# An overflow branch that is not taken: two nested TensorE loops written out as one loop with a long body

### Which function is being tuned?

```python
def moe(h, router_w, router_bias, w_gate, w_up, w_down):
    Bsz, T, D = h.shape                                   # T = 264 tokens, D = 1024
    t = h.reshape(Bsz * T, D)
    ...                                                   # router: top 2 of 16, within the best group of 4
    gate = jnp.sum(jax.nn.one_hot(idx, N_EXPERTS, dtype=jnp.float32) * wk[..., None], axis=1)
    a = jax.nn.silu(jnp.einsum('td,edf->tef', t, w_gate)) * jnp.einsum('td,edf->tef', t, w_up)
    a = a * gate.astype(a.dtype)[..., None]
    return jnp.einsum('tef,efd->td', a, w_down).reshape(Bsz, T, D)
```

### What was edited?

Only TensorE's side of the branch is rewritten. Before, one loop of 32 turns (two halves of 16 experts) held an inner loop over 4 rounds, with 16 products in its body, and an inner loop over 8 rounds, with 4. Now one loop of 16 turns holds both halves and all 12 rounds of each, written out: 2 x (4 x 16 + 8 x 4) = 192 products in the program where there were 20. The wait for emptied banks moves from ahead of each round to behind it, and a semaphore's value to wait for is the turn times a constant plus a count kept while the program is built. The flag is read and the branch decided as before.

```diff
                 with pe.If(many):
-                    with pe.Fori(0, 2 * NE) as h:
-
-                        with pe.Fori(0, 4) as r:
-
-                            pe.wait_ge(m["x"], h + 1)
-                            pe.wait_ge(m["evac"], h * 12 + (r + 1))
-                            pe.wait_ge(m["piece"], h * 384 + (r * 32 + 32))
-                            for b_ in range(2):
-                                for k in range(C):
-                                    i = pe.matmul(pj[b_][:, 0:P], piece[:, b_, k, :], xe[:, k, :],
-                                                  start=(k == 0), stop=(k == C - 1))
-                            i.then_inc(m["done"], 1)
-                        with pe.Fori(0, 8) as r:
-
-                            pe.wait_ge(m["evac"], h * 12 + (r + 5))
-                            pe.wait_ge(m["piece"], h * 384 + (r * 32 + 160))
-                            for k in range(FB):
-                                i = pe.matmul(pj[0][:, 0:P], piece[:, k // 2, k % 2, :], aT_more[:, k, :],
-                                              start=(k == 0), stop=(k == FB - 1))
-                            i.then_inc(m["done"], 1)
-                    pe.wait_ge(m["evac"], 24 * NE + 1)
+                    x, p_, ev = Tally(m["x"]), Tally(m["piece"]), Tally(m["evac"])
+                    ev.add()
+                    with turns(pe, NE, {x: 2, p_: 32 * 24, ev: 24}):
+                        for half in range(2):
+
+                            pe.wait_ge(m["x"], x.add())
+                            for rnd in range(12):
+
+                                pe.wait_ge(m["piece"], p_.add(32))
+                                if rnd < 4:
+                                    for b_ in range(2):
+                                        for k in range(C):
+                                            i = pe.matmul(pj[b_][:, 0:P], piece[:, b_, k, :], xe[:, k, :],
+                                                          start=(k == 0), stop=(k == C - 1))
+                                else:
+                                    for k in range(FB):
+                                        i = pe.matmul(pj[0][:, 0:P], piece[:, k // 2, k % 2, :], aT_more[:, k, :],
+                                                      start=(k == 0), stop=(k == FB - 1))
+                                i.then_inc(m["done"], 1)
+                                pe.wait_ge(m["evac"], ev.add())
                 with pe.Else():
                     pe.nop()
```

### Where does the old version spend its time?

How to read it: one execution, slowest core, us unless ns; L and a number is a source line. 1 busy time by engine, 2 the same in 40 slices (tenths; PEclk the granted TensorE clock), 3 DMA queues, 4 the chain that set the end, 5 groups by cost and what they waited for, 6 DMA issues and landing times.

```text
span 1413.1 us, 19549 instructions
## 1 busy us (share of the span) xinstructions
PE 1215.4 (86%) x7278; PEld 927.7 (66%) x7278; DVE 817.1 (58%) x1073; ACT 525.8 (37%) x629; POOL 100.3 (7%) x46
## 2 busy tenths in 40 slices
PE   5897967899999999899776788675779999999995
PEld 2785736688888887698532333235576888888874
DVE  1436455466655564645567667746675556665555
ACT  1432214555555552443011111123255555555421
POOL 0200001000000000000043223300000000000000
PEclk8799978999999999999855565577979999999998
DMA  9939055699999969723844687891728999999600
GB/s 339 370 118 384 2 206 211 247 393 360 334 338 347 339 214 373 260 74 122 305 138 152 209 297 268 298 358 59 257 101 283 346 334 341 337 336 340 227 11 32
DMA packets 143711, 355.29 MB, mean 251 GB/s; under 512 B 4706, under 2 KB 4899, under 8 KB 143652
## 3 DMA queue, kind: packets, MB, share of 16 engines
q1 hardware_dynamic: 142388, 350.91, 69.4%
q0 software_dynamic: 1264, 3.59, 0.8%
HBM read 351.20 MB, written 3.28 MB: 251 GB/s over the span
## 4 chain that ended last, share of the span: by engine, by line
PE 78%; DVE 13%; issue 4%; ACT 2%; DMA 2%; SPq 1%; ACTq 0%; DVEq 0%
PE gu L650 25%; PE pj L669 16%; PE pj L404 15%; PE tb L438 5%; PE gu L471 3%; PE tb L435 2%; PE pj L874 2%; DVE tokB L1928 2%; PE gu L844 2%; PE gu L843 2%; PE pj L505 2%; PE pj L832 2%; DMA wring<-in_ada_w 2%; DVE wring L1922 1%; PE pj L415 1%
## 5 line engine op out<-in xcount | busy, mean ns | idle before, releaser
L1753 DVE TENSOR_TENSOR wlo<-wring,whi 128x2048 fp32r<-128x2048 f32 x128 | 289.7, 2288 | 130.2 <-ACT whi L1285 130.2
L1285 ACT ACTIVATE whi<-wring 128x2048 fp32r<-128x2048 f32 x128 | 244.2, 1914 | 173.3 <-PE gu L650 137.5
L669 PEld LDWEIGHTS pj<-tokB,wring 128*128 128x128 f32 x2048 | 233.4, 192 | 5.2 <-issue 1.7
L669 PE MATMUL pj<-tokB,wring 128*128 128x96 f32 x2048 | 233.1, 275 | 1.4 <-issue 1.4
L650 PE MATMUL gu<-whi,xhi 128*96 128x512 f32 x512 | 207.1, 405 | 9.7 <-DVE xlo L1780 9.7
L650 PE MATMUL gu<-wlo,xhi 128*96 128x512 f32 x512 | 204.7, 400 | 0.0
L650 PE MATMUL gu<-whi,xlo 128*96 128x512 f32 x512 | 203.1, 397 | 0.0
L1175 ACT ACTIVATE reg<-pj 128x264 f32<-128x264 f32 (+2 forms) x152 | 69.0, 455 | 303.8 <-PE pj L669 154.6
L650 PEld LDWEIGHTS gu<-whi,xhi 128*96 128x96 f32 x512 | 84.2, 164 | 46.6 <-DVE xlo L1780 7.5
L650 PEld LDWEIGHTS gu<-whi,xlo 128*96 128x96 f32 x512 | 83.9, 164 | 37.3
L650 PEld LDWEIGHTS gu<-wlo,xhi 128*96 128x96 f32 x512 | 84.0, 164 | 33.3
(11 more groups left out here) (309 smaller groups left out, 1842.5 us busy)
## 6 DMA issues: line engine op xcount, KB each, us to landing
wring<-in_moe_w_gate SPq DMA_DIRECT2D x32, 2048.0 KB, 9.1
wring<-in_moe_w_up SPq DMA_DIRECT2D x32, 2048.0 KB, 10.2
wring<-in_moe_w_down SPq DMA_DIRECT2D x32, 2048.0 KB, 8.6
wring<-in_ada_w SPq DMA_DIRECT2D x24, 2048.0 KB, 15.7
wring<-in_cache_k SPq DMA_DIRECT2D x64, 512.0 KB, 5.1
wring<-in_cache_v SPq DMA_DIRECT2D x64, 512.0 KB, 4.9
wring<-in_a_w_in SPq DMA_DIRECT2D x4, 2048.0 KB, 24.7
wring<-in_a_w_out SPq DMA_DIRECT2D x2, 2048.0 KB, 16.4
```

The source lines that it names most:

```text
L669: m = pe.matmul(bank[:, i * WIN:(i + 1) * WIN], w[:, k, f * P:(f + 1) * P], aT[:, k, :], start=(k == 0), stop=(k == FB - 1))
L1285: act.activation(whi[q], quarter(wring, q, s), ACT.Copy).then_inc(hi_ready, 1)
L1753: dve.tensor_tensor(quarter(wlo, q, s), quarter(wring, q, s), whi[q].bitcast(F32), ALU.subtract).then_inc(lo_ready, 1)
```

### How long did it take before?

| | |
|---|---|
| time, median of 3 runs | 1414.97 us (1413.27 to 1415.23) |
| the profiled execution's own time | 1414.97 us |
| its span | 1413.1 us |
| TensorE matmul busy | 1215.4 us (86%), 7278 instructions |
| TensorE weight loads | 927.7 us (66%), 7278 instructions |
| VectorE busy | 817.1 us (58%) |
| ScalarE busy | 525.8 us (37%) |
| share of the chain that ended last | TensorE 78%, VectorE 13%, "issue" 4% |

### What was expected?

The prediction took TensorE to be on the path at both layers' branches, with an instruction fetch of 1.5 to 2 us each, 3 to 4 us in series: 1415.0 + 3.5 = 1418.5 us, range 1413.5 to 1424.

### Faster or slower?

New time over old: 1.0069, so slower.

The changed kernel takes 1424.95 us, the median of four runs (1423.40 to 1425.75), against 1415.10 us (1413.27 to 1416.20) for the kernel before on the same chip: a ratio of 1.0069, 95% interval 1.0052 to 1.0087. It is 9.85 us slower by the medians, 0.7%. The profiled execution has a span of 1421.9 us against 1413.1.

What follows compares the result with a forecast made beforehand.

Steps and rivals of the forecast that it cites:

- the branch's own work does not matter: Overflow branch, both layers: not taken, so no rewritten product runs and no moved wait is met; no time from these.
- the target would be absent: TensorE's jump over the branch, now 52 KB: target not held, fetch waited for with the queue empty; slower given 52%.
- The 40% case: TensorE's jump over the branch: it also holds 52 KB ahead, so time stays at 1415.0 us; chance 40%.
- The price of the fetch: TensorE's wait at each layer's branch: 1.5 to 2 us a layer, 3 to 4 us for two in series.
- nothing behind absorbs it: After the two branches: the added 3 to 4 us reach the kernel's time in full.

### Why was the prediction right in its direction and wrong in its size?

**The main cause.** The prediction was 1418.5 us, with 1413.5 to 1424 as its range; the kernel took 1424.95. It got 9.85 us slower because TensorE, in each of the two layers, jumps over an overflow branch that is not taken, and the code it jumps over grew from 20 calls to 192. The target of the jump is then no longer on hand, and TensorE, alone on the chain at that point, waits for it to be fetched. The wait between the last evacuated bank and the first transpose behind the branch went from 1.25 to 7.30 us in layer 0 and from 0.97 to 4.20 us in layer 1, and each of the longer waits holds the transfer of one instruction packet of 16 KB, which the short waits don't. With the short code put back in layer 1 alone, that layer's wait was 0.99 us again while layer 0's stayed at 7.40.

**That the branch's own work does not matter, as it is not taken: right.** Neither the written-out products nor the moved waits ran. The instruction counts of both traces are equal.

**That the target would be absent, and the wait exposed: right, though held at only 52%.** The prediction weighed it against the expert loop's jump back over some 30 KB, which shows no gap, and gave 40% to the case that code 52 KB ahead is held too. It is not: with 96 calls passed over (26 KB, at 68 bytes an instruction, an estimate from 37 packets of 16 KB and some 9,000 instructions) the waits were 7.25 and 4.58 us, and with 48 calls (13 KB) 1.41 and 1.07 us. The 40% case read reach ahead from reach behind. The code of the loop was already there: from 290 to 525 us of the kernel before, in layer 0's expert loop, TensorE was busy all the time and its queue brought in no packet. The target of the long branch was not: its packet came during the wait.

The Trainium skill, Runtime: NRT & Kernel Launch, section Instruction fetch mechanics, says that a taken branch to a page which is not held stalls on a fetch, in blocks of 16 KiB. The traces agree, with no packet in the waits at 13 KB and one in each of the waits at 26 KB. The same section gives TensorE an instruction memory of 128 KiB. The loop of 30 KB without a gap fits that, but a memory of that size did not spare a jump of 26 KB forward; for the reach ahead the measurement decides.

**The price of the fetch: the step that failed.** The prediction took 1.5 to 2 us a layer for the wait, 3.5 us in all. It cost 6.05 us in layer 0 and 3.23 us in layer 1, 9.28 in all, 2.7 times the term. The prediction had two transfers of the kernel before beside it, 3.4 and 5.0 us from issue to landing, and called them small. That fits only the second, of 0.2 KB; the first moved 459.5 KB, 28 times a packet. It then took about half of the lower one, noting that an engine makes the descriptors of those two, and no row supported that cut. What it took is little more than the packet's own transfer, which measured 1.0 to 1.4 us. In layer 1, with the DMA engines nearly idle, 1.63 us passed from the last evacuation until the packet began and 1.54 us from its end to the first transpose, and these were not in the price.

**The stream beside it: left out of the sum.** During layer 0's wait weights ran at 386 GB/s and a DMA share of 1.05, during layer 1's at 6 GB/s. With the stream held back in one execution, and TensorE's program untouched, layer 0's wait fell from 7.30 to 4.59 us. So 2.7 of the 6.05 us come from the weight loads, which the page before showed as a DMA row full at that point. They did not lengthen the packet (1.10 us beside the stream, 1.23 without) but put it off: it began 4.68 us after the last evacuation, and 1.88 us with the stream held back.

**The clock behind the wait: not foreseen.** The transposes that follow grew by 0.95 us in layer 0 and 0.28 us in layer 1. Here are layer 0's transposes, first in the kernel before and then in the changed one (stretch, length, busy time of PE, PEld, DVE, ACT and POOL, granted clock, DMA share, GB/s):

```profile
558.26:562.70 4.44, 4.44 (x26) 4.44 (x27) 2.86 (x5) 3.22 (x5) 0.00 (x0) 0.62 1.05 385
```

```profile
562.75:568.14 5.39, 5.39 (x26) 5.39 (x27) 3.11 (x5) 3.44 (x5) 0.00 (x0) 0.51 0.65 239
```

In the kernel before TensorE had stood idle for 1.9 us ahead of them; it began at 1.00, the level of 2.4 GHz, kept it for the first us and fell to 0.50, 1.2 GHz, behind it, so its mean is 0.62. In the changed kernel it had idled 7.9 us and was at 0.50 from the first transpose. Layer 1 has 0.55 before and 0.50 after. That it lies with the wait and not with the length of the program is seen where only layer 0 had the long code: layer 1's 16 transposes took 3.42 us at 0.55, against 3.69 in the changed kernel.

**That nothing behind absorbs it: right.** Layer 0's branch cost 7.00 us and was reached 1.57 us earlier, a net 5.43 us, and 5.34 were still there at layer 1's branch (last evacuation 1366.96 against 1372.30). The reverse also holds: the same long jump, added where TensorE waits 13.5 us for VectorE's reciprocal, fetched its packets within that wait and left the time at 1414.59 us, ratio 1.0001 (0.9989 to 1.0013).

### What carries over to other kernels?

Code that never runs has a price where an engine on the critical path must jump over it: keep a rarely taken branch short there (here 48 products, about 13 KB, still did without a fetch, and 96 did not; loops inside the branch keep it short), or put it where the engine waits for another anyway. Price such a jump by the whole wait and not by the packet alone: 3 to 4 us above the short jump with idle DMA engines and about 6 us beside a full weight stream, and add what the clock loses by the pause. That a long loop body turns without a gap says nothing of code ahead that has not run yet.

### What did the runs show of the hardware?

- The forward jump costs a step, not a slope: waits of 7.30 us over 192 calls and 7.25 us over 96 in layer 0, and 1.41 us over 48. Each of the seven long waits holds one instruction packet, none of the short ones does.
- With the DMA engines nearly idle four such waits were 4.08 to 4.59 us; beside 384 to 386 GB/s three were 7.25 to 7.40 us. The packet took 1.0 to 1.4 us in either case; beside the stream it began 4.6 to 4.7 us after the last evacuation instead of 1.6 to 1.9.
- Even the short branch is not free on the chain: in the one execution without TensorE's flag read and jump the wait was 0.04 us instead of 1.25 and 0.97 us, and each layer was 1.6 us shorter up to its row product.
